# Three chunks instead of two multiplied tile by tile behind each norm of a two-block transformer kernel

### What is the reference?

```python
# first block: layer 0 with a recurrent mixer, layer 1 with attention
for layer in range(2):
    x = norm(ALPHA * x + 0.5 * swiglu(x, ffn_w_in[layer, 0], ffn_w_out[layer, 0]))
    x = norm(ALPHA * x + mix(x))          # layer 0: rg_lru; layer 1: attention, k and v of layer 0
    x = norm(ALPHA * x + 0.5 * swiglu(x, ffn_w_in[layer, 1], ffn_w_out[layer, 1]))
    if layer == 0:
        k, v = split(x @ kv_w)
# second block: 16 meta tokens in front, 272 in all
h = norm(concat(meta, x))
for l in range(2):
    h = norm(ALPHA * h + hybrid(h) @ w_out[l])      # retention, pooling, forgetting attention
    h = norm(ALPHA * h + swiglu(h, w1, w3, w2))
return h[:, 16:]
```

### What does the change do?

The constant FIRST goes from 2 to 3, and the attention's queries get a constant of their own, FIRST_Q = 2. All other callers of `first_chunks` (rg, in1, kv, in2, in3, mix0, in4, mix1, in5) take three. Stage in0 uses FIRST in a loop of its own, chunk by chunk. Lines move down by one.

```diff
-FIRST = 2
+FIRST = 3
+FIRST_Q = 2
...
-        def first_chunks(st):
-
-            pe.wait_ge(w_lo_done, st.n0 + FIRST)
+        def first_chunks(st, count=FIRST):
+
+            pe.wait_ge(w_lo_done, st.n0 + count)
             for k in range(KD):
                 pe.wait_ge(x_ready, KD * x_of[st.name] + k + 1)
-                for j in range(FIRST):
+                for j in range(count):
                     last = x_products(st, (st.n0 + j) % SLOTS, k, j)
                     if k == KD - 1:
                         last.then_inc(chunk_used, 1)
...
             def query(s):
                 if s == 0:
-                    first_chunks(st)
-                if s >= FIRST:
+                    first_chunks(st, FIRST_Q)
+                if s >= FIRST_Q:
```

### What does the profiler show before the change?

One profiled execution on the slowest core, in us unless ns is written; L12 is line 12 of the kernel. 1 busy time (PEld: TensorE's weight loads), 2 busy tenths in 40 slices (PEclk: granted clock), 3 DMA queues, 4 the chain that ended last, 5 costly groups with the idle time before them and its releaser, 6 DMA issues.

```text
span 1782.7 us, 33321 instructions
## 1 busy us (share of the span) xinstructions
PE 1740.0 (98%) x11768; PEld 1578.0 (89%) x11768; DVE 1251.1 (70%) x2187; ACT 978.3 (55%) x1708; POOL 0.2 (0%) x4
## 2 busy tenths in 40 slices
PE   8999998999999999999899998999999999999998
PEld 7888998888899888888788888889999998888887
DVE  6776789777664776677777766768666567787765
ACT  5564595655355555466565534565434354565543
POOL 0000000000000000000000000000000000000000
PEclk9999999999999999999999998999999999999999
DMA  6565365466545666434456652433556534346662
GB/s 222 187 206 195 119 199 170 147 186 208 187 134 174 191 188 207 147 120 126 162 163 187 204 188 71 131 116 122 165 176 195 173 107 129 113 136 194 188 204 87
DMA packets 76638, 290.77 MB, mean 163 GB/s; under 512 B 9345, under 2 KB 11649, under 8 KB 76545
## 3 DMA queue, kind: packets, MB, share of 16 engines
q1 hardware_dynamic: 76544, 289.50, 51.1%
HBM read 288.42 MB, written 1.05 MB: 162 GB/s over the span
## 4 chain that ended last, share of the span: by engine, by line
PE 91%; DVE 5%; ACT 3%; issue 1%; DMA 0%; SPq 0%; ACTq 0%; DVEq 0%
PE psum L517 33%; PE psum L518 17%; PE psum L509 12%; PE psum L511 11%; PE psum L510 11%; PE psum L649 1%; PE psum L758 1%; DVE r_sq L1689 1%; DVE wlo L1525 1%; PE psum L644 1%; PE psum L596 1%; PE psum L881 1%; ACT whi L1064 1%; PE psum L888 1%; PE psum L860 0%
## 5 line engine op out<-in xcount | busy, mean ns | idle before, releaser
L1525 DVE TENSOR_TENSOR wlo<-raw,whi 128x1024 fp32r<-128x1024 f32 (+3 forms) x496 | 645.3, 1309 | 289.7 <-ACT whi L1064 288.7
L517 PE MATMUL psum<-x_split,whi 128*128 128x512 f32 x1760 | 618.5, 395 | 5.7 <-DVE x_split L1560 3.4
L1064 ACT ACTIVATE whi<-raw 128x1024 fp32r<-128x1024 f32 (+3 forms) x496 | 548.8, 1119 | 39.9 <-PE psum L511 21.3
L518 PE MATMUL psum<-x_split,wlo 128*128 128x256 f32 x1760 | 494.3, 281 | 0.0
L517 PEld LDWEIGHTS psum<-x_split,whi 128*128 128x128 f32 x1760 | 331.2, 188 | 84.2 <-issue 3.5
L509 PE MATMUL psum<-x_split,whi 128*128 128x272 f32 (+1 forms) x1184 | 346.7, 293 | 4.4 <-DVE x_split L1725 4.4
L511 PE MATMUL psum<-x_split,wlo 128*128 128x272 f32 (+1 forms) x1184 | 338.4, 286 | 0.0
L510 PE MATMUL psum<-x_split,whi 128*128 128x272 f32 (+1 forms) x1184 | 337.7, 285 | 0.0
L518 PEld LDWEIGHTS psum<-x_split,wlo 128*128 128x128 f32 x1760 | 331.6, 188 | 0.0
L517 PE MATMUL psum<-h_split,whi 128*128 128x512 f32 x770 | 272.1, 397 | 0.0
L509 PEld LDWEIGHTS psum<-x_split,whi 128*128 128x128 f32 x1184 | 223.6, 189 | 14.5 <-issue 8.6
(11 more groups left out here) (227 smaller groups left out, 1670.5 us busy)
## 6 DMA issues: line engine op xcount, KB each, us to landing
raw<-w_in SPq DMA_DIRECT2D x264, 512.0 KB, 3.5
raw<-w_out SPq DMA_DIRECT2D x96, 704.0 KB, 4.3
raw<-w_mix SPq DMA_DIRECT2D x44, 512.0 KB, 3.6
raw<-w_rg SPq DMA_DIRECT2D x25, 512.0 KB, 4.0
raw<-w_q SPq DMA_DIRECT2D x24, 512.0 KB, 3.5
raw<-w_mixo SPq DMA_DIRECT2D x16, 576.0 KB, 3.7
raw<-w_kv SPq DMA_DIRECT2D x16, 512.0 KB, 3.6
raw<-w_rg_out SPq DMA_DIRECT2D x8, 640.0 KB, 4.0
```

Source lines behind the costliest of these rows:

```text
L517: nc.tensor.matmul(ps[:, bank, :], whi[slot][:, w], split, start=start, stop=False)
L518: return nc.tensor.matmul(part(bank, 0), wlo[slot][:, w], split[:, 0], start=False, stop=stop)
L1064: nc.scalar.activation(whi[slot][:, 0:cols], raw[slot][:, 0:cols], ACT.Copy).then_inc(w_hi_done, count)
L1525: V.tensor_tensor(wlo[slot][:, 0:cols], raw[slot][:, 0:cols], f(whi[slot][:, 0:cols]), ALU.subtract).then_inc(w_lo_done, 1)
```

### How fast was the old version?

| | |
|---|---|
| three executions | 1782.37, 1784.18 (median), 1784.32 us |
| the profiled execution | 1784.5 us, of it 1782.7 us from first to last instruction (the span) |
| PE busy | 1740.0 us (98%), 11768 matmuls |
| DVE busy | 1251.1 us (70%) |
| ACT busy | 978.3 us (55%) |
| DMA | 290.77 MB, mean 163 GB/s |
| mean granted clock of PE | 0.990 of full speed |

### What was expected?

The prediction took TensorE (PE), with 91% of the chain, to bound the kernel. 1784.5 us plus 16.1 of stage terms plus 3.0 of lost clock gave 1803.6 us, range 1796 to 1810.

### Did it help?

Run time went up by 1.1%.

The changed kernel took 1802.89 us (median of five executions, 1802.84 to 1804.56), the kernel before, on the same chip, 1783.28 us (five, 1782.37 to 1784.32). The ratio is 1.0111, with a 95% interval of 1.0099 to 1.0122: slower by 1.1%. The forecast was 1803.6 us. The profiled execution of after took 1802.89 us, of it 1801.1 us in the span, 18.4 us more than before.

What follows compares the result with a forecast made beforehand.

Steps and rivals of the forecast that it cites:

- Three chunks fill the arrival, and PE is behind DVE from then on: Behind a norm, PE waits only 0.25 us at tile two; gain 0.8 us at most per stage waiting there.
- Chunk 0 ends later, and ACT's queue with it: Behind norms, ACT starts 1.1 (rg) to 2.6 us (mix0) later; stages with norms lose 1.1 to 2.6 us each.
- in2 waits 4.6 us, then 2.1 us: In in2, PE waits for the third chunk's split, then at chunk 3: +6.6 us, the largest term.
- The mechanisms' sum, 16.1 us: All stage terms added, without the clock: losses behind norms and in in2, less 0.7 us gained in kv.
- The mis-sized terms: Forecast losses of single stages: in3 +1.3, in1 and in5 +1.1 each, mix1 +1.7, in2 +6.6 us.
- The clock, +3.0 us: Two new low-clock stretches of PE behind new waits, 1.5 us each.
- rg_out, put at 0: Stage rg_out was forecast to keep its length: 0 us.
- The rival that every new wait lowers the clock: Five low stretches (two in in2, one each in rg, mix0, mix1) at 1.5 us: 1808.1 us; chance 0.20.
- The two rivals without a loss behind the norms: Banks emptied in time, only in2 loses: 1786.4 us, chance 0.04; arrival filled and in2 not waiting: 1779.8 us, chance 0.02.

Runs made afterwards that it cites:

- run 5: The kernel before, with kv alone at three chunks: 1781.88 us against 1782.88 before, ratio 0.9993.
- run 9: Kernel before, with only chunk 2's first product moved into the gap ahead of tile two behind norms, and kv at three chunks: 1781.52 us, ratio 0.9989.
- run 1: The changed kernel, with in2 alone back at two chunks: 1797.46 us, ratio 1.0075.
- run 2: The kernel before, with in2 alone at three chunks: 1791.31 us, ratio 1.0043.
- run 3: The changed kernel, with in2's two waits filled by 36 and 18 matmuls whose result is not used: 1800.51 us, ratio 1.0089.
- run 4: The changed kernel, with in2's chunks 2 and 3 split earlier, at kv's end ahead of V's copies: 1795.27 us, ratio 1.0067.
- run 8: Kernel before, with rg, in1, in3, in4, in5 at three chunks and 16 unused matmuls behind in4's chunk 3: 1789.31 us, ratio 1.0035.
- run 7: The kernel before, with rg, in1, in3, in4 and in5 alone at three chunks: 1791.17 us, ratio 1.0048.
- run 6: The kernel before, with mix0 and mix1 alone at three chunks: 1787.40 us, ratio 1.0024.

### Why was the prediction right?

The time came within 0.7 us, by the mechanisms it named. That it came so close is in part luck: two of its sums were off in opposite directions, the mechanisms by some 1.8 us too little, the clock by some 2.5 too much.

- **Three chunks fill the arrival, and PE is behind DVE from then on.** Right: 0.15 us beyond a slot at tile two (0.25 forecast), and chunks 2 to 4 of rg 0.75 us earlier (0.8 forecast).
- **Chunk 0 ends later, and ACT's queue with it.** Right. ACT in rg began 1.2 us later on the clock of the span (1.1 forecast), in mix0 13.58 us later (1126.80 against 1113.22), 11.6 of them brought along from earlier stages: 1.9 (2.6 forecast). The wait for `rot` in mix0 ends 13.57 us later (1144.49 against 1130.92): ACT's lateness comes through to PE whole. PE met the chain where it was looked for: the gate of rg after 2.31 us (2.4 forecast), `wlo` at chunk 6 of in1, and the rotations; 2.10 us of the mixes' wait stand at chunk 6, shortly ahead. Runs 5 and 9 show the cause: lateness without a wait costs nothing, and without the lateness the loss is gone. The rule of the Trainium skill (Perfetto Trace Analysis, Matmuls) that one group's banks should be emptied while the next multiplies was met in before by two chunks of cover. After, one chunk is left, and PE waits for a bank in in1 (0.84 us, released by `whole`): the banks are as many as before, but the emptying no longer ends beneath the next group.
- **in2 waits 4.6 us, then 2.1 us.** Right to a tenth: 4.66 and 2.06; runs 1 to 4 show that this is the stage's own, that the waits are worth 7.0 us (6.6 forecast), and that the place of the split makes them.
- **The mechanisms' sum, 16.1 us, was too small.** Freed of the clock, by the runs in which the clock around a stage was 1.00 or as in before, the terms are: rg 1.3, in1 1.4, kv -0.7, in2 7.0 (run 3), in3 1.8 (run 1, where the clock behind the attention was low as in before), mix0 2.5 (run 1), in4 1.3 (run 8), mix1 1.9 (how much later chunk 0 was used), in5 1.4 (run 7). That is 17.9, an estimate since it joins several executions. The mis-sized terms are in3 (1.3), in1, in5 (1.1 each), mix1 (1.7) and in2 (6.6), each a little low.
- **The clock, +3.0 us, was too large as a net cost.** in2's two low stretches came as counted and cost 2.9 us, and in4's, which was not counted, 1.5. But 18.4 - 17.9 leaves only 0.5 us net. The forecast counted new stretches alone and none that go; stretches that before had in places where PE is the bound were gone, though. The window of the norm behind the attention, ahead of in3, in before:

```profile
892.00:900.00 8.00, 8.00 (x39) 7.80 (x39) 5.95 (x14) 2.83 (x6) 0.00 (x0) 0.57 0.45 158
```

  The same place in after, 11.2 us later:

```profile
903.00:912.00 9.00, 8.04 (x53) 6.95 (x53) 7.90 (x18) 3.99 (x9) 0.00 (x0) 1.00 0.41 141
```

  That is why in3's term reads +0.44 and not 1.8. And mix1's moved onto work that was waited for anyway. Added up over the span, the low stretches last 36.9 us in before and 35.7 in after. And rg_out, put at 0, was spared: its term is -0.60 in after, but +1.13 to +1.26 in the traces of all five runs that also have three chunks in rg (1, 3, 4, 7, 8), with a low stretch of 10.2 us there against 3.4 in before and in after; with two chunks in rg (runs 2, 5, 6, 9) it is +0.03 to +0.04. So with three chunks in rg, five executions of six lose some 1.2 us more in rg_out, and the forecast had no term for it; what makes the stretch longer there was not tried.
- **The rival that every new wait lowers the clock** (five stretches, 1808.1 us) fell for after: the time is 5 us below it, and the new wait of rg's gate, 2.31 us long, was followed by a clock of 1.00.

```profile
220.00:226.00 6.00, 5.07 (x41) 4.95 (x42) 5.50 (x11) 5.97 (x12) 0.00 (x0) 1.00 0.21 55
```

  Behind the same wait the clock was 0.72 in runs 1 and 3, and 1.00 in runs 4, 7 and 8. The Trainium skill (TensorE: Matmul & The Clock Gate, "Why this matters for your kernels") warns that an idle gap between bursts brings the lower clock. In2 and in4 agree (0.55 and 0.58 in the three microseconds behind the wait), and filling the gap took the stretch away in both (runs 3 and 8); the executions of rg differ.
- **The two rivals without a loss behind the norms** fell with the rows of rg, in1 and the mixes, where PE waits for the chain, and the last of them with in2's wait as well.

### What carries over to other kernels?

Work that is drawn into a gap is paid for by what it pushes back: interleaved groups end together, so ask what queues behind the end of the first and how much cover is left; filling only the gap itself cost nothing, and gained 0.1% at most, which one comparison doesn't tell. A function that several callers share is to be priced at each caller: half of the loss came from the one stage that has no gap and whose third operand is made late. Where a clock moves with the idle time, judge an edit by the stages that it touches, and a whole time only beside the mean granted clock.

### What was not expected of the hardware?

- The low stretches of the clock are not simply added by new waits. Before and after have almost the same sum of them (36.9 and 35.7 us, mean clock 0.990 in both), in part at different places; with one edit undone (run 1) the mean was 0.985 and the time some 4 us above what the stages' own terms give. Unchanged stages moved by up to 1.9 us (mix0 in runs 2 and 7, whose traces lack the stretch that before has on the rotated scores). What decides from execution to execution where a stretch falls stays open: no run here was made to set it.
- A low stretch can be free. On mix1's chunk 6 it moved a wait from in front of PE's work into that work, and the stage's term was +0.38 where run 6, with the free stretch on mix0's chunk 6 instead, had +2.31 (0.4 of it by another stretch).
- Where the waits of in2 and in4 were filled with unused matmuls, the clock behind them was 1.00 (runs 3 and 8), and that was worth some 1.5 us for each stretch (2.9 for in2's two, 1.5 for in4's).
